# Turning the merged sum block by block amid the last branch's outputs, and moving two gate matmuls

### What is the reference?

```python
    o_attn = windowed_gqa(...)       # (256, 512)
    o_delta = delta_branch(...)      # (256, 512), chunked scan in both directions
    o_pool = pool_branch(...)        # (256, 512)
    branches = jnp.stack([o_attn, o_delta, o_pool], axis=2)
    up = jnp.einsum('bsnc,ncd->bsnd', branches, w_branch)
    gate = jax.nn.sigmoid(gates.reshape(B, S, N_BRANCH, D_MODEL))
    merged = jnp.sum(gate * up, axis=2)
    return merged @ w_out
...
    h = layer_norm(DEEPNORM_ALPHA * h + y, ...)
    # then dense SwiGLU (layer 0) or top-2-of-8 experts (layer 1), and a second layer norm
```

### Which lines change?

The merged sum is turned in banks 4 to 7, one group of four blocks after the third of the delta branch's four outputs, two after the fourth, and one amid the output product, whose banks become 0 to 3. The first half of the output product's depth is done block by block. The splits of ScalarE and VectorE follow that order. In the scan of the second pair of steps, two more gate matmuls come early (one in "grow", one in "y1_1"), two fewer in "rest", and at level 2 the fill comes ahead of `scan_state(1)`.

```diff
-FILLS += [("grow", 5), ("x0_2", 2), ("x0_3", 1)]
-FILLS += [(f"{what}{lev}_1", n) for lev in range(1, LEVELS) for what, n in (("y", 1), ("u", 2))]
+FILLS += [("grow", 6), ("x0_2", 2), ("x0_3", 1)]
+FILLS += [(f"{what}{lev}_1", n + (lev == 1 and what == "y")) for lev in range(1, LEVELS) for what, n in (("y", 1), ("u", 2))]
...
                     if lev == 2:
+                        fill(f"u{lev}_1")
                         scan_state(1)
+                        continue
...
+                def turn_merged(i):
+
+                    T, kq = i // 2, i % 2
+                    pe.wait_ge(up_ev, 4 + i + 1)
+                    pe.wait_ge(mrg, 4 + 2 * kq + T + 1)
+                    for j in range(4):
+                        k = 4 * kq + j
+                        last = t.transpose(ps[4 + i][:, j * P:j * P + P], merged[:, T, k * P:k * P + P], ident)
+                    last.then_inc(mt_mm, 1)
+
                 for j in range(4):
...
                     last.then_inc(up_mm, 1)
-
-                pe.wait_ge(mrg, 8)
-                for i in (0, 2, 1, 3):
-                    T, kq = i // 2, i % 2
-                    for j in range(4):
-                        k = 4 * kq + j
-                        last = t.transpose(ps[i][:, j * P:j * P + P], merged[:, T, k * P:k * P + P], ident)
-                    last.then_inc(mt_mm, 1)
+                    if j == 2:
+                        turn_merged(0)
+
+                turn_merged(2)
+                turn_merged(1)
...
-                    return three(ps[4 + 2 * hf + T][:, :], hTh[:, k, tok], hTl[:, k, tok], hi[:, c], lo[:, c], k == 0, k == KT - 1)
-
-                for s in range(4):
-                    if s % 2 == 0:
-                        pe.wait_ge(mt_d, s + 2)
+                    return three(ps[2 * hf + T][:, :], hTh[:, k, tok], hTl[:, k, tok], hi[:, c], lo[:, c], k == 0, k == KT - 1)
+
+                for T in range(NT):
+                    pe.wait_ge(mt_d, T + 1)
+                    pe.wait_ge(up_ev, 8 + T + 1)
+                    for s in range(2):
+                        for k2 in range(2):
+                            last = out_part(0, T, s, k2)
+                        if T:
+                            last.then_inc(p1_mm, 1)
+                    if T == 0:
+                        turn_merged(3)
+                pe.wait_ge(mt_d, 4)
+                for s in range(2, 4):
                     for T in range(NT):
...
+                pe.wait_ge(up_ev, 12)
...
-                for n in range(7, 15):
-                    mix_high(n)
-                for i in (0, 2, 1, 3):
+                def merged_high(i):
                     act.wait_ge(mt_mm, (1, 3, 2, 4)[i])
...
+                for n in range(7, 14):
+                    mix_high(n)
+                merged_high(0)
+                mix_high(14)
+                merged_high(2)
+                merged_high(1)
+                mix_high(15)
+                merged_high(3)
+                for n in range(16, 20):
                     mix_high(n)
...
-                mix_low(12)
-                for k in range(8, 12):
-                    merge(k)
-                mix_low(13)
-                mix_low(14)
-                for i in (0, 2, 1, 3):
+                def merged_low(i):
...
+                mix_low(12)
+                mix_low(13)
+                for k in range(8, 11):
+                    merge(k)
+                merged_low(0)
+                merge(11)
+                merged_low(2)
+                merged_low(1)
+                mix_low(14)
+                merged_low(3)
...
-                        residual(T, hf, 4 + 2 * hf + T, res1)
+                        residual(T, hf, 2 * hf + T, res1)
```

More of the change, by code:

```diff
@@ L1934, in _ @@
                 sigmoid(10, 2)
-                for n in range(7, 15):
-                    mix_high(n)
-                for i in (0, 2, 1, 3):
+                def merged_high(i):
                     act.wait_ge(mt_mm, (1, 3, 2, 4)[i])
                     f(hTh[:, 4 * (i % 2):4 * (i % 2) + 4, (i // 2) * P:(i // 2) * P + P],
-                      ps[i][:, :].rearrange("p (j q) -> p j q", j=4)).then_inc(mt_a, 1)
-                for n in range(15, 20):
+                      ps[4 + i][:, :].rearrange("p (j q) -> p j q", j=4)).then_inc(mt_a, 1)
+                for n in range(7, 14):
[7 more added lines that the diff above has]
+                for n in range(16, 20):
                     mix_high(n)
@@ L2340, in _ @@
                     kq = slice(4 * (i % 2), 4 * (i % 2) + 4)
-                    tt(hTl[:, kq, c], ps[i][:, :].rearrange("p (j q) -> p j q", j=4), hTh[:, kq, c].bitcast(F32), ALU.subtract).then_inc(mt_d, 1)
+                    tt(hTl[:, kq, c], ps[4 + i][:, :].rearrange("p (j q) -> p j q", j=4), hTh[:, kq, c].bitcast(F32), ALU.subtract).then_inc(mt_d, 1)
+                mix_low(12)
[8 more added lines that the diff above has]
+                merged_low(3)
                 for n in range(15, 20):
```

### What does the profiler show before the change?

The page is one execution under the profiler, slowest core; times in us unless marked ns, Lnnn a source line. Parts: engine busy times, 40 slices in busy tenths (PEclk is TensorE's granted clock), DMA queues, the critical chain, the costliest instruction groups (busy, mean ns, idle before and its releaser), DMA issues.

```text
span 1917.3 us, 35742 instructions
## 1 busy us (share of the span) xinstructions
PE 1807.3 (94%) x14160; PEld 1461.2 (76%) x14160; DVE 1398.8 (73%) x1598; ACT 1163.3 (61%) x1428; POOL 243.8 (13%) x207
## 2 busy tenths in 40 slices
PE   7999899899969999899899999999999999999993
PEld 6866557799969766567688888888888888888882
DVE  5744436655568534346799999999999899998996
ACT  4562216344434742242678888888888888888873
POOL 3304322300024113303100000000000000000001
PEclk9999999999989999999899999999999999999997
DMA  7531126865243312058699999999999999999972
GB/s 268 170 144 47 47 90 266 312 270 217 90 162 147 140 45 74 20 198 333 250 380 361 396 372 376 382 364 391 376 377 380 367 393 375 378 378 363 392 298 77
DMA packets 43912, 501.67 MB, mean 262 GB/s; under 512 B 5224, under 2 KB 5768, under 8 KB 15264
## 3 DMA queue, kind: packets, MB, share of 16 engines
q1 hardware_dynamic: 34512, 467.94, 63.1%
q0 software_dynamic: 9296, 32.20, 4.8%
HBM read 479.67 MB, written 20.45 MB: 261 GB/s over the span
## 4 chain that ended last, share of the span: by engine, by line
PE 87%; DVE 6%; issue 2%; ACT 2%; DMA 2%; POOL 0%; SPq 0%; ACTq 0%; DVEq 0%; POOLq 0%
PE ps L976 85%; DVE M L2028 2%; PE ps L1606 1%; DMA ring<-in_w_in 1%; DVE h L2028 1%; DVE lo_ring L2025 1%; DVE M L2031 1%; ACT M L1650 1%; ACT w_hi L1650 0%; PE ps L1638 0%; DVE lnst L2350 0%; PE ps L1173 0%; PE ps L1478 0%; DMA strip<-yrows,row_of 0%; DVE M L2025 0%
## 5 line engine op out<-in xcount | busy, mean ns | idle before, releaser
L2025 DVE TENSOR_TENSOR lo_ring<-ring,w_hi 128x1024 fp32r<-128x1024 f32 x388 | 462.2, 1223 | 42.0 <-ACT w_hi L1650 22.5
L1650 ACT ACTIVATE w_hi<-ring 128x1024 fp32r<-128x1024 f32 x388 | 402.4, 1058 | 71.9 <-PE ps L976 65.1
L2025 DVE TENSOR_TENSOR lo_extra<-M,w_hi 128x1024 fp32r<-128x1024 f32 x288 | 344.9, 1223 | 23.2 <-ACT w_hi L1650 6.1
L976 PE MATMUL ps<-w_hi,xgh 128*128 128x512 f32 x896 | 355.2, 396 | 4.3 <-DVE lo_ring L2025 2.2
L976 PE MATMUL ps<-w_hi,xgl 128*128 128x512 f32 x896 | 349.7, 390 | 0.0
L1650 ACT ACTIVATE w_hi<-M 128x1024 fp32r<-128x1024 f32 x288 | 300.7, 1059 | 50.3 <-PE ps L976 50.3
L1650 ACT ACTIVATE M<-ps 128x512 f32<-128x512 f32 (+3 forms) x254 | 135.6, 544 | 268.9 <-PE ps L976 253.0
L976 PE MATMUL ps<-lo_ring,xgh 128*128 128x512 f32 x576 | 224.3, 389 | 0.0
L976 PEld LDWEIGHTS ps<-w_hi,xgh 128*128 128x128 f32 x896 | 168.2, 188 | 42.4 <-DVE lo_ring L2025 7.2
L976 PE MATMUL ps<-ring,hT 128*128 128x512 f32 (+2 forms) x512 | 198.8, 531 | 0.3 <-issue 0.3
L976 PEld LDWEIGHTS ps<-w_hi,xgl 128*128 128x128 f32 x896 | 168.2, 188 | 36.0
(11 more groups left out here) (228 smaller groups left out, 3138.3 us busy)
## 6 DMA issues: line engine op xcount, KB each, us to landing
ring<-in_moe_wg SPq DMA_DIRECT2D x41, 2048.0 KB, 9.0
ring<-in_moe_wu SPq DMA_DIRECT2D x32, 2048.0 KB, 9.4
M<-in_moe_wd SPq DMA_DIRECT2D x32, 2048.0 KB, 9.2
M<-in_moe_wu SPq DMA_DIRECT2D x24, 2048.0 KB, 9.8
ring<-in_moe_wd SPq DMA_DIRECT2D x24, 2048.0 KB, 9.7
ring<-in_w_in SPq DMA_DIRECT2D x22, 2048.0 KB, 7.6
M<-in_moe_wg SPq DMA_DIRECT2D x16, 2048.0 KB, 9.4
ring<-in_ffn_w SPq DMA_DIRECT2D x9, 2048.0 KB, 9.3
```

Of the source, the lines that this page charges most:

```text
L976: return t.matmul(o, a, b, start=start, stop=stop, skip_group_check=shared)
L1650: return nc.scalar.activation(o, i, func, **kw)
L2025: return v.tensor_tensor(o, a, b, op)
```

### What were the times without the change?

| what | value |
|---|---|
| median of 3 runs | 1921.31 us (1918.61 to 1924.26) |
| profiled execution | 1918.87 us, span 1917.3 us |
| TensorE (PE) busy | 1807.3 us, 94% of the span |
| VectorE (DVE) busy | 1398.8 us, 73% |
| ScalarE (ACT) busy | 1163.3 us, 61% |
| GpSimd (POOL) busy | 243.8 us, 13% |
| chain that ended last | PE 87%, DVE 6%, issue 2%, ACT 2%, DMA 2% |
| granted clock, mean | 0.975 of full |

### Did it help?

New time over old: 0.9944, so faster.

The changed kernel takes 1907.19 us (median of 7 runs, 1905.85 to 1910.54). The kernel before, run again beside it, has a median of 1918.61 us over all 7 runs. The ratio is 0.9944, 95% interval 0.9931 to 0.9957: about 10.7 us less (0.0056 x 1918.6), between 8.2 and 13.2. The profiled execution took 1905.93 us.

What follows compares the result with a forecast made beforehand. TensorE was taken as the bound at the seam, except where it waits. 6.4 - 1.6 - 0.6 gave about 4 us a layer, 8 us in two, plus 0 to 1 us from gate matmuls: 1913.5 us, range 1908.5 to 1919.

Steps and rivals of the forecast that it cites:

- The seam: Between the last branch's products and the output product, once a layer: 6.4 - 1.6 - 0.6 = about 4 us gained.
- the 3.03 us wait ahead of the turns: TensorE's idle before the turns in each layer, removed by putting 12 branch and later 12 output matmuls ahead of last blocks.
- the low clock around them: Granted clock 0.70 and 0.65 at the turns and first output products, costing the first output matmuls some 0.7 us more.
- the turns would cost about 1.6 us: The 16 turns at the seam stay, at the higher clock about 1.6 us instead of 2.7, an estimate.
- the first turn would wait 0.6 us: First turn, after the third output at about 325.0, waits some 0.6 us for GpSimd's fifth add, near 325.5.
- the sentence that VectorE had room: At the seam, VectorE and ScalarE were said to have room; no size given.
- The gate matmuls: Two a layer, about 0.5 us each, moved within the scan; help only where TensorE idles: 0 to 1 us in all.
- The rival: First turn waits in a chain of merge, add, turn, split; with the longer scan, gain eaten, 1923 us; slower 0.06.
- Its other half: Scan's state matmuls behind a gate matmul lengthen the scan's chain by about 1 us a level; part of the 1923 us case.

### Why the prediction held in direction and missed in time

The forecast was 1913.5 us, faster, in a range of 1908.5 to 1919. The direction held; the time, 1907.19 us, lies 1.3 us below the range. As a difference it was 7.8 us forecast against 10.7 us (8.2 to 13.2) measured. Part of the miss is the level: the kernel before had a median of 1921.31 us in the 3 runs that the forecast started from, and 1918.61 us over 7. Counted as a difference the range would hold the measured 10.7 us, but partly by luck: the terms behind it missed in opposite directions.

**The cause of the outcome.** Two parts of the change each take away standstill of TensorE: turning the merged sum block by block, amid products (the new seam), and two gate matmuls a layer laid into standstill of the scan. The new seam alone measured a ratio of 0.9963 (0.9949 to 0.9978) and gains 3.0 us in each layer in its trace. The moved gate matmuls alone, with the fill of level 2 ahead of the state update, measured 0.9952, 9.2 us less (5.6 to 12.9), with 4.0 and 4.8 us gained in the two layers' scans. The whole change measured 0.9944.

**The seam: the mechanism held, the size was off.** The forecast counted 6.4 us a layer of waiting, turning and matmuls slowed by the clock. It said that the 3.03 us wait ahead of the turns and the low clock around them would go, that the turns would cost about 1.6 us at the full clock, and that the first turn would wait 0.6 us: 4 us a layer. The clock did stay at 1.00, where it had been 0.70 and 0.65. The first turn waited 1.78 us, and the gain was 3.0 us a layer. The turns took 1.5 us of TensorE's time, as forecast. The term that was mis-sized is the wait, and with it the sentence that VectorE had room. The change also puts a 1024-column split of VectorE ahead of the last branch's gate products, and GpSimd's fifth add, for which the first turn waits, came late by it. With that split put behind the third of those products, all else as changed, the wait was gone and each seam gained 4.7 us. That is the forecast's own sum without a wait (6.4 less 1.5 to 1.6); and its 0.6 us was a slip besides. At the forecast's 1.4 us an add from 317.52 us the fifth lands at 324.5 us, ahead of the 325.0 us at which the turn could start, and not at 325.5; in the trace of the kernel before it ends at 324.79 us.

That split took 2.31 us instead of 1.22. It started at 321.15 us, while a GpSimd add was running (320.10 to 322.37 us). This add in turn took 2.27 us instead of 1.29, and had started while the split before it was running (319.63 to 321.22 us). Splits and adds read two operands each from SBUF. The Trainium skill ("SBUF — State Buffer", section "Who interferes with whom") says that a VectorE instruction with two SBUF inputs contends with a GpSimd instruction that reads SBUF, and that the one that comes second is blocked. The trace agrees: each of the two is about 1 us too long, and each started second; counted from the end of the one ahead, the add takes 1.15 us and the split 1.09 us, close to their 1.29 and 1.22 us alone. The gate products, with one operand in PSUM, keep their 0.68 us. The kernel before paid for the same overlap in its 3.03 us wait: the last add, which ended the wait, started beside a split and took 2.17 us; in the changed kernel no split is beside it and it takes 1.30 us.

**The gate matmuls: the step that failed.** The forecast counted 0 to 1 us for them, on the ground that TensorE's waits in the scan were few and without a named releaser; alone, with the fill of level 2, they gave 9.2 us. That reading missed a wait that is named: 1.17 us for VectorE, in both layers, right behind the place to which one of them moves. It stands in the same view as the waits that the forecast read, from 215 to 272 us:

```profile
PE ps L976 <- DVE M L2186: 1.2, 1, 1.2
```

And the forecast priced a wait by its length alone, and a gate matmul at 0.5 us, where one more took 0.86 us (1.98 against 1.12 us). In layer 1 the wait, the pause of 1.28 us behind it and a drop of the granted clock to 0.51 stand in a row; the next two gate matmuls took 3.62 us instead of 1.98. With a gate matmul in the wait it was 0.32 us, and in layer 1 the clock stayed at 1.00 at this place in all five kernels that have one there; in the three that don't (the kernel before, the new seam alone, two matmuls moved to a level without a wait) the drop is in every trace. The Trainium skill ("TensorE: Matmul & The Clock Gate", section "What's actually happening") describes the lower clock as the default that activity releases; the trace of layer 1 agrees in so far as the drop followed the standstill and went with it.

Layer 0 shows that the drop is not a fixed price of the wait. There the same wait of 1.17 us (ahead of 219.29 us) and a pause of 0.95 us were followed by gate matmuls at full speed in the kernel before:

```profile
221.05 0.58 PE L976 MATMUL ps<-M 64*64 64x64 f32 x24 [0.95 <-issue]
221.56 1.98 PE L976 MATMUL ps<-ring,hT 128*128 128x512 f32 x4
```

Of the three traces with the wait, the new seam alone has the drop right there (0.50 from 221.2 us), and the other two have it later in the same scan (from 232.8 and 234.6 us).

It is the place that pays. Two gate matmuls moved to a level without a wait left the time as it was (1.0002, 0.9989 to 1.0015). One moved to the 1.17 us wait gave 0.9981 (0.9971 to 0.9990), both moved to where the change has them 0.9970 (0.9957 to 0.9983). Where the second is moved too, a pause of 0.54 us ahead of the first inverses of the second pair, seen in layer 0 of the kernel before, is gone. The pause behind the 1.17 us wait also hangs on the second matmul: it was 0.88 to 1.37 us in both layers of the four kernels without it, the one with only the wait filled among them, and 0.66 us or less in both layers of the four with it. Whether the second would do this by itself no run shows.

**The rival** of the forecast, a chain of merge, add, turn and split that eats the gain (1923 us), did exist, in the 1.78 us wait, and was worth 1.7 us a layer against 4.7; it did not turn the result. Its other half, a scan made longer by about 1 us a level behind the moved gate matmuls, did not show: with them alone the two scans gained 4.0 and 4.8 us.

**What stays open.** The parts add up to more than the whole: 0.9963 x 0.9952 = 0.9915, against 0.9944 (0.9931 to 0.9957); with the intervals of the two factors the product is about 0.989 to 0.994, so that noise may be a part of it. Where the change's own trace gave something back, it was about 0.75 us at the start of the dense product: the clock was at 0.50 for 10.2 us there, and for 6.8 us before. The traces of both kernels with the new fills and the old seam lose 1.3 us there too, that with one matmul moved 1.1 us, those of the new seam alone and of the later split nothing. The windows, before and then after:

```profile
362.50:369.30 6.80, 3.77 (x18) 3.72 (x18) 6.05 (x7) 4.55 (x6) 6.50 (x12) 0.50 0.97 339
369.30:372.70 3.40, 3.40 (x30) 3.40 (x29) 1.14 (x1) 2.21 (x2) 3.40 (x8) 0.99 1.03 396
```

```profile
355.60:362.40 6.80, 2.13 (x9) 1.77 (x10) 5.40 (x7) 3.71 (x5) 4.89 (x9) 0.50 0.97 348
362.40:365.80 3.40, 3.40 (x17) 3.40 (x18) 3.09 (x3) 1.27 (x2) 3.40 (x8) 0.50 1.01 402
```

So the lower clock that the new seam took from the turns and the first output products (3.4 us in layer 0 of the kernel before) can come back at the dense product. It is not bound to the 3.03 us wait either: in layer 0 two of the five traces with that wait ran the turns at the full clock. No run took this apart. Nor did one settle what the pauses of 0.3 to 2.0 us amid runs of small matmuls are. Their sum and the place of the clock's drop differ from trace to trace, also where the scan's code is the same: the scan of layer 0 took 1.7 us less in the trace of the new seam alone than in that of the kernel before, which has the same scan, and it gained 1.4 us in the changed kernel's against 4.1 us with the split later. The changed kernel's has a drop to 0.50 at 236.2 us, for 3.4 us; the one with the split later has none. So a single trace gives layer 0's share to no better than 2 or 3 us.

### What carries over to other kernels?

A filler matmul is worth what the standstill at its place costs: look for named waits right behind a fill, and look whether a stretch at the lower clock follows, which costs more than the wait. When an elementwise instruction with two SBUF operands is moved beside GpSimd's adds, expect both to become longer, as here; put it behind the instruction that feeds GpSimd, not ahead of it. And turning a result block by block pays in full only if the first block's producer chain is kept as early as it was: 3.0 us a seam with the chain late, 4.7 us with it early.

### What did the runs show that was not expected?

A VectorE split of 128x1024 took 1.22 us alone and 2.31 us when it started beside a GpSimd add; an add of 128x512 that started beside a split took 2.27 us instead of 1.29. One move of such a split, by three instructions, changed the kernel's ratio from 0.9944 to 0.9914. Filling a wait of 1.17 us gave layer 1's scan 2.3 us, since 1.64 us of half-speed matmuls behind it went too, and layer 0's, where that drop did not follow, 0.7 us.
